# Differential-attention tail with the output computed transposed

**Profiler page.** One profiled execution on the slowest core, in us unless ns is written; L12 is line 12 of the kernel. 1 busy time (PEld: TensorE's weight loads), 2 busy tenths in 40 slices (PEclk: granted clock), 3 DMA queues, 4 the chain that ended last, 5 costly groups with the idle time before them and its releaser, 6 DMA issues.

```text
span 2396.8 us, 27969 instructions; the slowest of 8 cores (2380.6 to 2396.8 us)
## 1 busy us (share of the span) xinstructions
PE 1373.3 (57%) x8523; PEld 844.1 (35%) x8523; DVE 814.4 (34%) x2042; ACT 537.4 (22%) x1096; POOL 116.8 (5%) x140
## 2 busy tenths in 40 slices
PE   4127894598745445647373244444444444685987
PEld 3114452254433232424141133333333332352555
DVE  1013114421364405363636134333433341135211
ACT  1001101210101111313222144334433441102110
POOL 0110100010000010000000100000000000000100
PEclk9998997699855566758585566666676666897999
DMA  8993921592300062222111412111201004424925
GB/s 176 144 153 55 136 27 22 73 132 39 49 1 1 0 88 40 23 40 23 16 13 18 58 25 31 17 19 27 31 14 18 19 9 70 71 36 70 128 44 102
DMA packets 178931, 123.51 MB, mean 52 GB/s; under 512 B 36468, under 2 KB 176356, under 8 KB 178788
## 3 DMA queue, kind: packets, MB, share of 16 engines
q0 software_dynamic: 143184, 95.98, 30.6%
q1 hardware_dynamic: 35604, 25.74, 5.1%
HBM read 206.13 MB, written 11.55 MB: 91 GB/s over the span
## 4 chain that ended last, share of the span: by engine, by line
PE 48%; DVE 17%; DMA 15%; issue 11%; ACT 7%; DVEq 1%; POOL 0%; ACTq 0%; SPq 0%; POOLq 0%
PE ps L573 12%; PE ps L598 7%; DMA wring<-w_ada 4%; PE ps L1445 4%; PE ps L1373 3%; DMA wring<-w_in 3%; DMA wring<-f1w 3%; PE ps L1277 2%; PE ps L942 2%; PE ps L1225 2%; PE ps L982 2%; PE ps L954 2%; ACT wring L1214 2%; PE ps L924 1%; PE pst L1192 1%
## 5 line engine op out<-in xcount | busy, mean ns | idle before, releaser
L573 PE MATMUL ps<-hh_own,wring 128*128 128x512 bf16 (+1 forms) x1408 | 241.6, 336 | 58.1 <-DVE hh_own L532 45.5
L573 PEld LDWEIGHTS ps<-hh_own,wring 128*128 128x128 bf16 x1408 | 140.4, 100 | 159.7 <-issue 73.9
L573 PE MATMUL ps<-hh_full,wring 128*128 128x512 bf16 (+1 forms) x704 | 121.0, 336 | 31.4 <-DVE hh_full L532 22.7
L583 DVE TENSOR_TENSOR ffn_go<-ffn_silo,ps 128x512 bf16<-128x512 f32 x88 | 48.8, 555 | 206.8 <-PE ps L573 206.8
L598 PE MATMUL ps<-ffn_go,ffn_w2o 128*128 128x512 bf16 (+1 forms) x704 | 114.9, 326 | 2.0 <-DVE ffn_go L583 1.9
L573 PEld LDWEIGHTS ps<-hh_full,wring 128*128 128x128 bf16 x704 | 70.2, 100 | 82.4 <-issue 40.4
L1192 PE MATMUL pst<-idb,a_kb_s 128*64 128x128 bf16 x192 | 24.8, 310 | 120.3 <-DVE a_kb_s L1396 114.9
L581 ACT ACTIVATE ffn_silo<-ps 128x512 f32<-128x512 f32 x88 | 43.1, 490 | 200.6 <-PE ps L573 200.6
L598 PEld LDWEIGHTS ps<-ffn_go,ffn_w2o 128*128 128x128 bf16 x704 | 68.7, 98 | 48.2 <-issue 2.8
L1445 PE MATMUL ps<-hh,wring 128*128 128x512 bf16 (+1 forms) x256 | 50.2, 341 | 46.2 <-DMA wring<-w_in 46.2
L942 PE MATMUL ps<-hh,wring 128*128 128x256 bf16 x384 | 50.3, 298 | 35.9 <-DMA wring<-w_in 35.9
(11 more groups left out here) (402 smaller groups left out, 2472.6 us busy)
## 6 DMA issues: line engine op xcount, KB each, us to landing
wring<-f1w POOLq DMA_DIRECT2D x20, 1024.0 KB, 20.9
wring<-w_ada POOLq DMA_DIRECT2D x18, 1024.0 KB, 25.4
wring<-f2w POOLq DMA_DIRECT2D x10, 1024.0 KB, 17.5
wring<-w_in POOLq DMA_DIRECT2D x16, 512.0 KB, 7.1
wa<-w_in POOLq DMA_DIRECT2D x24, 256.0 KB, 4.2
ffn_w2f<-f1w POOLq DMA_DIRECT2D x4, 1408.0 KB, 20.0
ffn_w2o<-f1w POOLq DMA_DIRECT2D x4, 1408.0 KB, 20.0
ffn_w2o<-f2w POOLq DMA_DIRECT2D x4, 1408.0 KB, 20.7
```

The source lines that it names most:

```text
L573: inst = nc.tensor.matmul(ps[:, 0:n], wv[:, kc, j * 128:(j + 1) * 128], hh[:, kc, t0:t0 + n], start=(kc == 0), stop=(kc == KC - 1))
L583: P.op("dve", lambda p3=p3, fc=fc, t0=t0, n=n, sil=sil: nc.vector.tensor_tensor(gT[:, fc, t0 - tb:t0 - tb + n], sil[:, 0:n], p3[:, 0:n], A ...
```

**Starting point.**

| | before |
|---|---|
| time, median of 2 runs | 2435.65 us (2404.53 to 2466.78) |
| time of the profiled execution | 2397.89 us |
| its span (slowest core) | 2396.8 us |
| PE busy | 1373.3 us (57%) |
| DVE busy | 814.4 us (34%) |
| ACT busy | 537.4 us (22%) |
| chain that ended last | PE 48%, DVE 17%, DMA 15%, issue 11%, ACT 7% |
| attention stage, 1396 to 1994 us: PE / DVE / ACT busy | 281.5 / 226.0 / 244.8 us of 598, mean granted clock 0.65 |

**Computes.**

```python
def diff_attention(q, k, v, lam):
    ...
        s = jnp.einsum('bqhcd,bkhcd->bhcqk', qi, kf) * scale
        pr = jax.nn.softmax(s, axis=-1)
        w = pr[:, :, 0] - lam * pr[:, :, 1]
        return jnp.einsum('bhqk,bkhv->bqhv', w, vf)
...
    att = diff_attention(q_att, keys, vals, lam)
    att = (rmsnorm(att, p['g_sub'][l]) * (1.0 - lam_init)).reshape(B, T, DA_WIDTH)
```

**Modification.** The matmul of the exponentials with the values takes the values as weights and the 512 exponentials as moving columns, so that the output has value channels on partitions and queries along the row. The sums come from a second matmul with a matrix of ones, repeated on all partitions. The reciprocals, the combination and the normalisation work in this layout; the sum of squares over channels is a further matmul with ones. The last multiply writes `attT`. `gsubc` holds `g_sub` as one value per partition instead of a broadcast row.

```diff
-        psA, b_psA = k.next_ps()
-        psB, b_psB = k.next_ps()
+        psO, b_psO = k.next_ps()
+        psD, b_psD = k.next_ps()
         def mm():
-            for c, pb in ((0, psA), (1, psB)):
-                for qt in range(2):
-                    for kt in range(nkt):
-                        Et, _ = Eget(kt)
-                        inst = nc.tensor.matmul(pb[:, qt * 256:qt * 256 + 129], Et[:, c * 256 + qt * 128:c * 256 + (qt + 1) * 128],
-                                                vaug[:, kt, 0:129], start=(kt == 0), stop=(kt == nkt - 1))
+            for kt in range(nkt):
+                Et, _ = Eget(kt)
+                nc.tensor.matmul(psO[:, 0:512], vaug[:, kt, 0:128], Et, start=(kt == 0), stop=(kt == nkt - 1))
+                inst = nc.tensor.matmul(psD[:, 0:512], onesb[:], Et, start=(kt == 0), stop=(kt == nkt - 1))
             return inst
...
-        P.op("dve", lambda: nc.vector.reciprocal(ssc[:, 8:10], vA[:, :, 128]), ...)
-        P.op("dve", lambda: nc.vector.reciprocal(ssc[:, 10:12], vB[:, :, 128]), ...)
-        P.op("dve", lambda: nc.vector.tensor_tensor(ssc[:, 10:12], ssc[:, 10:12], lsc[:, 2:3].to_broadcast([128, 2]), ALU.mult), ...)
-        P.op("dve", lambda: nc.vector.tensor_tensor(t3, vB[:, :, 0:128], ssc[:, 10:12]..., ALU.mult), ...)
-        yield P.op("dve", lambda: nc.vector.tensor_tensor(o3, vA[:, :, 0:128], ssc[:, 8:10]..., ALU.mult), ...)
-        yield P.op("dve", lambda: nc.vector.tensor_tensor(osb[:], osb[:], ot2[:], ALU.add), ...)
-        yield P.op("act", lambda: nc.scalar.activation(out=ot2[:], in_=osb[:], func=AF.Square), ...)
-        yield P.op("dve", lambda: nc.vector.tensor_reduce(ssc[:, 12:14], t3, AX.X, ALU.add), ...)
-        yield P.op("act", lambda: nc.scalar.activation(out=ssc[:, 12:14], in_=ssc[:, 12:14], func=AF.Sqrt, ...), ...)
-        yield P.op("dve", lambda: nc.vector.reciprocal(ssc[:, 12:14], ssc[:, 12:14]), ...)
-        yield P.op("dve", lambda: nc.vector.tensor_tensor(o3, o3, ssc[:, 12:14]..., ALU.mult), ...)
-        yield P.op("dve", lambda: nc.vector.tensor_tensor(a3, o3, gsub[:]..., ALU.mult), ...)
-        pt, b_pt = k.next_pst()
-        def tr():
-            nc.tensor.transpose(pt[:, 0:128], ab[:, 0:128], idb[:])
-            return nc.tensor.transpose(pt[:, 128:256], ab[:, 128:256], idb[:])
-        P.op("pe", tr, reads=[b_ab, b_idb], writes=[b_pt])
-        yield P.op("act", lambda: nc.scalar.copy(attT[:, h, tok0:tok0 + 256], pt[:, 0:256]), ...)
+        P.op("dve", lambda: nc.vector.reciprocal(o12[:], psD[:, 0:512]), ...)
+        yield P.op("dve", lambda: nc.vector.tensor_tensor(o12[:], psO[:, 0:512], o12[:], ALU.mult), ...)
+        yield P.op("dve", lambda: nc.vector.scalar_tensor_tensor(out=osb[:], in0=o12[:, 256:512], scalar=lsc[:, 2:3],
+                                                                 in1=o12[:, 0:256], op0=ALU.mult, op1=ALU.add), ...)
+        yield P.op("act", lambda: nc.scalar.activation(out=sqb[:], in_=osb[:], func=AF.Square), ...)
+        psS, b_psS = k.next_ps()
+        P.op("pe", lambda: nc.tensor.matmul(psS[:, 0:256], onesb[:], sqb[:], start=True, stop=True), ...)
+        yield P.op("act", lambda: nc.scalar.activation(out=ot2[:], in_=psS[:, 0:256], func=AF.Sqrt, scale=1.0 / 128.0, ...), ...)
+        yield P.op("dve", lambda: nc.vector.reciprocal(ot2[:], ot2[:]), ...)
+        yield P.op("dve", lambda: nc.vector.scalar_tensor_tensor(out=attT[:, h, tok0:tok0 + 256], in0=osb[:],
+                                                                 scalar=gsubc[:, 0:1], in1=ot2[:], op0=ALU.mult, op1=ALU.mult), ...)
```

More of the change, by code:

```diff
@@ L1142, in emit_attn @@
         P.dma("sp", gqk[:, j * 64:(j + 1) * 64], I[nm].partition_broadcast(128), writes=[b_gqk])
-    gsub, b_gsub = sb("gsub", [128, 128], stack=ph)
-    P.dma("sp", gsub[:], I["g_sub"].partition_broadcast(128), writes=[b_gsub])
-    P.op("dve", lambda: nc.vector.tensor_scalar(gsub[:], gsub[:], 1.0 - LAM_INIT, None, ALU.mult), reads=[b_gsub], writes=[b_gsub])
+    onesb, b_onesb = k.c["onesb"]
+    gsubc, b_gsubc = sb("gsubc", [128, 1], stack=ph)
+    with nc.allow_non_contiguous_dma(reason="g_sub as a per-partition column"):
+        P.dma("sp", gsubc[:], I["g_sub"].rearrange("(p one) -> p one", one=1), writes=[b_gsubc])
+    P.op("dve", lambda: nc.vector.tensor_scalar(gsubc[:], gsubc[:], 1.0 - LAM_INIT, None, ALU.mult), reads=[b_gsubc], writes=[b_gsubc])
     lamt, b_lamt = sb("lamt", [128, 256], stack=ph)
@@ L1167, in bufset @@
         spec = [("ssc", [128, 16], F32), ("qT", [64, 2, 256], BF16), ("kT", [64, 2, nkt * 128], BF16),
-                ("vaug", [128, nkt, 144], BF16), ("osb", [128, 256], F32), ("ot2", [128, 256], F32), ("ab", [128, 256], BF16)]
+                ("vaug", [128, nkt, 144], BF16), ("osb", [128, 256], F32), ("ot2", [128, 256], F32), ("o12", [128, 512], F32), ("sqb", [128, 256], BF16)]
         if sample:
@@ L1203, in tail @@
         ot2, b_ot2 = B["ot2"]
-        ab, b_ab = B["ab"]
         tok0 = u * 256
@@ L1254, in tr @@
-        def tr():
-            nc.tensor.transpose(pt[:, 0:128], ab[:, 0:128], idb[:])
-            return nc.tensor.transpose(pt[:, 128:256], ab[:, 128:256], idb[:])
-        P.op("pe", tr, reads=[b_ab, b_idb], writes=[b_pt])
-        yield P.op("act", lambda: nc.scalar.copy(attT[:, h, tok0:tok0 + 256], pt[:, 0:256]), reads=[b_pt], writes=[b_attT])
+            for kt in range(nkt):
+                Et, _ = Eget(kt)
+                nc.tensor.matmul(psO[:, 0:512], vaug[:, kt, 0:128], Et, start=(kt == 0), stop=(kt == nkt - 1))
+                inst = nc.tensor.matmul(psD[:, 0:512], onesb[:], Et, start=(kt == 0), stop=(kt == nkt - 1))
@@ new lines, in mm @@
+            return inst
+        P.op("pe", mm, reads=[Eget(0)[1], Eget(nkt - 1)[1], b_vaug, b_onesb], writes=[b_psO, b_psD])
+        o12, b_o12 = B["o12"]
+        P.op("dve", lambda: nc.vector.reciprocal(o12[:], psD[:, 0:512]), reads=[b_psD], writes=[b_o12])
+        yield P.op("dve", lambda: nc.vector.tensor_tensor(o12[:], psO[:, 0:512], o12[:], ALU.mult), reads=[b_psO, b_o12], writes=[b_o12])
+        yield P.op("dve", lambda: nc.vector.scalar_tensor_tensor(out=osb[:], in0=o12[:, 256:512], scalar=lsc[:, 2:3], in1=o12[:, 0:256],
+                                                                 op0=ALU.mult, op1=ALU.add), reads=[b_o12, b_lsc], writes=[b_osb])
@@ new lines, in tail @@
+        sqb, b_sqb = B["sqb"]
+        yield P.op("act", lambda: nc.scalar.activation(out=sqb[:], in_=osb[:], func=AF.Square), reads=[b_osb], writes=[b_sqb])
+        psS, b_psS = k.next_ps()
+        P.op("pe", lambda: nc.tensor.matmul(psS[:, 0:256], onesb[:], sqb[:], start=True, stop=True), reads=[b_sqb, b_onesb], writes=[b_psS])
+        yield P.op("act", lambda: nc.scalar.activation(out=ot2[:], in_=psS[:, 0:256], func=AF.Sqrt, scale=1.0 / 128.0, bias=epst[:, 0:1]),
+                   reads=[b_psS, b_eps], writes=[b_ot2])
@@ L1260, in prompt_iter @@
+        yield P.op("dve", lambda: nc.vector.reciprocal(ot2[:], ot2[:]), reads=[b_ot2], writes=[b_ot2])
+        yield P.op("dve", lambda: nc.vector.scalar_tensor_tensor(out=attT[:, h, tok0:tok0 + 256], in0=osb[:], scalar=gsubc[:, 0:1], in1=ot2[:],
+                                                                 op0=ALU.mult, op1=ALU.mult),
+                   reads=[b_osb, b_gsubc, b_ot2], writes=[b_attT])
     def prompt_iter(h, u, B, wa, b_wa):
```

**Outcome.** Slower: a run takes 3.0% more time than it did.

| | before | after |
|---|---|---|
| time, median | 2399.23 us (10 runs) | 2475.18 us (11 runs) |
| ratio after / before | | 1.0305, 95% interval 1.0284 to 1.0326 |
| time of the profiled execution | 2397.89 us | 2472.6 us |
| its span, slowest core (core 1 in both) | 2396.8 us | 2471.5 us |
| mean span of the 8 cores | 2389.8 us | 2456.3 us |

The change made the kernel 3.05% slower, some 73 us. All chains, timelines and stretches shown are of core 1.

What follows compares the result with a forecast made beforehand. No engine is full; a chain through the sample lane sets the pace. 5.0 + 0.8 + 3.5 - 1.6 = 7.7 us a head, about 62 us over 8 heads, giving 2497 or 2460 us by start; forecast 2485, range 2430 to 2540.

Steps and rivals of the forecast that it cites:

- Prompt lanes: Prompt tails during the sample lane's rotary arithmetic: wide DVE reciprocals and multiplies add 5.0 us a head, longer product matmuls 0.8 us.
- The step that carried the forecast: Attention stage: prompt lanes' work is interleaved into the sample lane's chain on the same in-order engines, so it lengthens that chain.
- The rival in the forecast: Prompt lanes' wide reciprocals slip into DVE's idle time, product at higher clock: some +1 us a head, 2440 us; within 2%: 0.33.
- Sample product: Sample lane's product with the values: 24 matmuls of 512 columns take 8.2 us instead of 4.71, +3.5 us a head.
- Saved behind the product: From sample product's end to TensorE's next head: without transposes holding TensorE, 7.0 us becomes about 5.4, -1.6 us a head.
- Second reciprocal: 1.75 us on DVE, taken as free: prompt lanes' in the exponentials where DVE idles, sample lane's beside the next projections.

**Why the prediction was right.**

The forecast was slower, 2485 us with a range of 2430 to 2540; measured were 2475 us against 2399 us before, 3.05% slower. Its sum said 7.7 us more for each of the 8 heads, 62 us in all, and the traces show 8.4 us (80.2 to 88.6), 68 us. That the 2485 us came so near is in part luck: the start was taken between 2398 and 2436 us, the two times known then, and measured later at 2399; from there the sum gives 2461 us, 14 us too low, and the start taken too high made up for it.

**Main cause.** The old layout kept one softmax sum per partition and took two reciprocals of 128x2 a lane, 0.17 us each. In the transposed layout the sums lie along the row, repeated on all partitions, and the reciprocal is 128x512, 3.35 us on DVE (VectorE). A head has three, one in each of the two prompt lanes and one in the sample lane, and all stand on the chain of waits. These three are the main cost. With them cut down to 2 columns and everything else of the change left in, the kernel took 2383 us, 0.5% faster than before (ratio 0.9952) and by the ratios 85 us faster than with them. With the prompt lanes' two alone taken out it took 2413 us, with the sample lane's alone 2425 us. In the other direction, one 128x512 reciprocal put into each prompt lane of the old kernel made it 2.3% slower, 54 us.

**Prompt lanes, forecast +5.0 us for DVE and +0.8 us for their product.** Measured +6.2 us, from 6.85 to 13.03 us between the start of the prompt lanes' product with the values and the DVE instruction that ends the sample lane's rotary arithmetic. The step that carried the forecast is in-order issue: the prompt lanes belong to other tokens, but their reciprocals were emitted before the sample lane's rotary multiplies, which had to wait behind them. That DVE was busy for 38% of the attention (226 of 598 us) gave them no room, as its idle time lay elsewhere. The rival in the forecast, that they slip into idle time and the kernel ends at 2440 us, was this step's opposite and is refuted by both the removal and the addition.

**Sample product, forecast +3.5 us.** Measured +3.4 us, 4.69 to 8.10 us. The 48 matmuls of 129 columns became 24 of 512, which doubles the columns streamed. The first 13 come 0.43 us apart and the last 11 0.215 us apart, at 1.2 and 2.4 GHz; the forecast had taken that into account with 8.2 us. The Trainium skill, in "TensorE: Matmul & The Clock Gate", section "Wait — 56ns, not 53.3ns?", gives 426.7 and 215.7 ns from start to start for 512 columns at the two levels; the trace agrees.

**Saved behind the product, forecast -1.6 us.** Measured -0.8 us, 6.60 to 5.77 us from DVE's first instruction after the sample product to TensorE's next head. This term was mis-sized by half. The multiply that writes 128x512 in f32 took 0.69 us, not the 0.56 of the bf16 form it was read from; the combining instruction took 0.49 us, not 0.42; the gaps took the rest; and the old stretch, counted from DVE's first instruction, was 6.6 us, not the 7.0 counted from the end of the matmuls in the chain. Dropping the transposes did free TensorE early: with the sample lane's wide reciprocal cut down the stretch was 2.59 us, 4.0 us less than before. The reciprocal put 3.2 us of that back.

**Second reciprocal, forecast as free.** Shown: with the 128x256 one cut to 2 columns in all lanes the period of a head stayed at 88.6 us; the time was 2466 us, and the interval of its ratio (1.0263 to 1.0311) contains that of the change, 1.0305.

**What the sum left out.** The stretch of the exponentials became 0.5 us shorter, 16.81 to 16.29 us, which no run took apart (with all three wide reciprocals cut down it was 16.30 us, so they are not the reason). And a wait in front of TensorE had a second price here: with the sample lane's reciprocal gone the idle time before the next head's projections fell from 5.5 to 2.3 us, and the projections, the same instructions, got 2.2 us faster, since in 32 of 56 cases (8 cores, 7 heads each) they ran at 2.4 GHz from the start, where they had started at 1.2 GHz. This does not enter the difference to the kernel before, which had an idle stretch of 6.5 us there and paid the same (45.2 against 45.4 us), but it is why 3.2 us taken from DVE there were worth 5.6 us a head.

**What to carry to other kernels.**

Before transposing an output to save transposes, list what per-row scalars turn into: a value that was one column becomes a full row, and a reciprocal costs by the columns it covers. Price such an operation from a row of the same operation and width in the trace, not from a multiply; here that row existed, 3353 ns for 128x512, and nearly gave the answer. Then look at which in-order engine the wide instruction sits in and what was emitted behind it: the same lanes had a 1.7 us reciprocal that cost nothing and a 3.4 us one that cost all of its length.

**What the hardware showed beside that.**

- A DVE reciprocal of 128x512 took 3353 ns, a multiply of that shape in f32 692 ns, and the time of the reciprocal was the same from PSUM (3353 to 3358 ns) as from SBUF (3353 ns). From 2 to 256 to 512 columns it goes 0.17, 1.75, 3.35 us, so some 6.2 ns a column. The Trainium skill, in "VectorE: DVE Perf Modes", section "First, the fixed hardware budget", says that the division is iterated by arithmetic units with a repeat count of 8. No run here looks inside the instruction; that it took nearly five times as long as the multiply does not speak against it.
- TensorE's granted clock at the start of a run of matmuls went with what the engine did before. Behind 5.5 us without matmuls the projections started at 0.50 of full clock (1.2 GHz). With 2.6 to 3.0 us between the sample lane's product with the values and the projections, they ran at 1.00 (2.4 GHz) for 6 us where the product had had a mean of 0.64 to 0.69, and fell back within 3 us where it had had 0.71 to 0.78 (36 and 76 starts, in the kernels with the sample lane's wide reciprocal and with all three taken out).
- A product of 24 matmuls of 512 columns took 8.1 us, since its last 11 came 0.215 us apart; one of 13 such matmuls stayed at 0.43 us each and took 5.7 us. Leaving out 46% of the matmuls saved 29% of the time.
